# Expert choice from unscaled logits, and one-hot products in one pass on split rows

**Trace summary.** The page is one execution under the profiler, slowest core; times in us unless marked ns, Lnnn a source line. Parts: engine busy times, 40 slices in busy tenths (PEclk is TensorE's granted clock), DMA queues, the critical chain, the costliest instruction groups (busy, mean ns, idle before and its releaser), DMA issues.

```text
span 1988.0 us, 30487 instructions
## 1 busy us (share of the span) xinstructions
PE 1896.5 (95%) x11337; PEld 1665.2 (84%) x11337; DVE 1307.3 (66%) x1398; ACT 1098.8 (55%) x1291; POOL 158.5 (8%) x158
## 2 busy tenths in 40 slices
PE   6899999999999897999999999999999999999993
PEld 5688888889767676999989999989999989999983
DVE  6433323463455416888867888877988877898775
ACT  5322222353456424667666667666766667676563
POOL 1000000000000000111100111100111101011102
PEclk8999999999999898999999999999999999999997
DMA  6122421335000206899889898899888899888996
GB/s 213 64 75 81 141 85 56 114 107 189 1 1 1 64 1 210 305 310 307 281 299 330 304 310 311 279 305 329 308 306 309 292 315 321 309 307 306 303 310 229
DMA packets 242988, 431.74 MB, mean 217 GB/s; under 512 B 13728, under 2 KB 64976, under 8 KB 242832
## 3 DMA queue, kind: packets, MB, share of 16 engines
q1 hardware_dynamic: 237216, 415.22, 61.7%
q0 software_dynamic: 4544, 15.21, 2.1%
q10 hardware_dynamic: 1136, 0.06, 0.0%
HBM read 421.78 MB, written 12.78 MB: 219 GB/s over the span
## 4 chain that ended last, share of the span: by engine, by line
PE 91%; DVE 4%; DMA 2%; ACT 2%; issue 1%; POOL 0%; SPq 0%; POOLq 0%; DVEq 0%; ACTq 0%
PE psum L1814 24%; PE psum L1815 9%; PE psum L335 8%; PE psum L1833 8%; PE psum L336 8%; PE psum L337 8%; PE psum L1835 8%; PE psum L1834 8%; PE psum L1667 2%; PE psum L1634 1%; PE psum L1808 1%; PE psum L1595 1%; PE psum L1597 1%; PE psum L1596 1%; PE psum L1715 1%
## 5 line engine op out<-in xcount | busy, mean ns | idle before, releaser
L1203 DVE TENSOR_TENSOR mw_lo<-mw_raw,mw_hi 128x1024 fp32r<-128x1024 f32 x675 | 846.5, 1290 | 127.6 <-ACT mw_hi L811 121.2
L811 ACT ACTIVATE mw_hi<-mw_raw 128x1024 fp32r<-128x1024 f32 x675 | 691.9, 1055 | 208.9 <-DMA mw_raw<-in_moe_out_dram 111.7
L1814 PE MATMUL psum<-x_sel,mw_hi 128*128 128x288 f32 x1792 | 446.5, 340 | 4.3 <-DVE mw_lo L1203 3.1
L1815 PE MATMUL psum<-x_sel,mw_lo 128*128 128x144 f32 x1792 | 412.3, 230 | 0.0
L1814 PEld LDWEIGHTS psum<-x_sel,mw_hi 128*128 128x128 f32 x1792 | 338.0, 189 | 9.4 <-DVE mw_lo L1203 3.3
L1815 PEld LDWEIGHTS psum<-x_sel,mw_lo 128*128 128x128 f32 x1792 | 343.6, 192 | 2.3
L1814 PE MATMUL psum<-hid,mw_hi 128*128 128x288 f32 x896 | 229.2, 345 | 0.0
L1815 PE MATMUL psum<-hid,mw_lo 128*128 128x144 f32 x896 | 207.5, 232 | 0.0
L335 PE MATMUL psum<-hT_hi,w_hi 128*128 128x512 f32 x496 | 196.2, 396 | 9.6 <-DVE hT_lo L1035 7.7
L336 PE MATMUL psum<-hT_lo,w_hi 128*128 128x512 f32 x496 | 194.2, 392 | 0.0
L337 PE MATMUL psum<-hT_hi,w_lo 128*128 128x512 f32 x496 | 193.7, 391 | 0.0
(11 more groups left out here) (281 smaller groups left out, 2563.1 us busy)
## 6 DMA issues: line engine op xcount, KB each, us to landing
mw_raw<-in_moe_in_dram SPq DMA_DIRECT2D x448, 512.0 KB, 5.1
mw_raw<-in_moe_out_dram SPq DMA_DIRECT2D x224, 512.0 KB, 5.9
raw<-in_ffn_in_dram SPq DMA_DIRECT2D x22, 1024.0 KB, 5.1
raw<-in_w_kv_dram SPq DMA_DIRECT2D x8, 1024.0 KB, 5.5
raw<-in_ffn_out_dram SPq DMA_DIRECT2D x8, 768.0 KB, 4.8
raw<-in_ffn_out_dram SPq DMA_DIRECT2D x8, 640.0 KB, 4.3
raw<-in_w_q_dram SPq DMA_DIRECT2D x4, 1024.0 KB, 5.2
raw<-in_w_o_dram SPq DMA_DIRECT2D x4, 1024.0 KB, 6.1
```

The source lines that it names most:

```text
L811: act.activation(mw_hi[:, off % MR, :], mw_raw[:, off % MR, :], ACT.Copy).then_inc(m_hi, 1)
L1203: dve.tensor_tensor(mw_lo[:, off % MR, :], mw_raw[:, off % MR, :], mw_hi[:, off % MR, :].bitcast(F32), ALU.subtract).then_inc(m_lo, 1)
L1814: pe.matmul(both, whi, x, start=start_, stop=False, skip_group_check=True)
L1815: return pe.matmul(o[:, 0:NW], wlo, x[:, 0, :], start=False, stop=stop_, skip_group_check=True)
```

**Old kernel.**

| | before |
|---|---|
| median of 3 runs | 1989.08 us |
| profiled execution, its own time | 1989.61 us |
| its span | 1988.0 us |
| TensorE busy | 1896.5 us (95%) |
| VectorE busy | 1307.3 us (66%) |
| ScalarE busy | 1098.8 us (55%) |
| DMA, mean over the span | 217 GB/s |
| TensorE share of the chain that ended last | 91% |

**Computes.**

```python
h = rmsnorm(x, g_ffn[l])
logits = hf.astype(jnp.float32) @ w_router.astype(jnp.float32)     # (512, 8)
top_v, top_e = lax.top_k(logits, TOP_K)                            # TOP_K = 2
gates = jax.nn.softmax(top_v, axis=-1)
...                                                                # order the tokens by expert
xs = hf[tok_buf].reshape(n_blk, EXPERT_BLOCK, D)
g, u = jnp.split(xb @ w_in[e], 2, axis=-1)                         # per block, its expert's weights
ys = (jax.nn.silu(g) * u) @ w_out[e]
y = jnp.zeros_like(hf).at[tok_buf].add(ys * gate_buf[:, None])
```

**Patch.** The largest two logits are taken before `rstd_tok` is applied, which scales all eight of a token alike; only their difference is scaled, for the gate. The four per-block mask operations become one each, the ranks are one product with the triangle and four with ones, all in `F32R`. The normalised rows are split in `hr_hi` (ScalarE) and `hr_lo` (VectorE, and GpSimd for the first block of tokens), and picked by an unscaled one-hot `pick_1`. A token number is the sum of two parts, each its own column of `tok_r`.

```diff
             act.activation(rstd_tok[:, :], psum[:, 4, 0:TT], ACT.Sqrt, ...)
             keep_x2(DT - 1)
+            act.wait_ge(rstd_ready, 3)
+            act.wait_ge(x2_kept, DT)
+            act.activation(h_rows[:, 0, :], x2_rows[:, 0, :], ACT.Copy, scale=rstd_tok[:, 0:1]).then_inc(h_ready, 1)
+            for u in range(TT):
+                act.activation(hr_hi[:, u, :], x2_rows[:, u, :], ACT.Copy,
+                               scale=rstd_tok[:, u:u + 1]).then_inc(hr_hi_ready, 1)
             act.wait_ge(gap_ready, 1)
...
             for k in range(DT):
                 keep_x(0, k)
-                if k % 2:
+                if k % 2 and k > 1:
                     act.activation(h_rows[:, k // 2, :], x2_rows[:, k // 2, :], ACT.Copy, ...)
...
# GpSimd
+            pool.wait_ge(hr_hi_ready, 1)
+            pool.wait_ge(h_ready, 1)
+            pool.tensor_tensor(hr_lo[:, 0, :], h_rows[:, 0, :], hr_hi[:, 0, :].bitcast(F32), ALU.subtract)...
...
# VectorE
+            dve.wait_ge(logits_done, 1)
+            chained(dve.tensor_copy(logits[:, :, :], psum[:, 5, 0:TT * NE]...))
+            for t in range(TT):
+                i = dve.max(top_v[:, t, :], logits[:, t, :])
+            chained(i)
+            for t in range(TT):
+                i = dve.max_index(top_i[:, t, :], top_v[:, t, :], logits[:, t, :])
+            chained(i)
+            chained(dve.tensor_copy(top_f[:, :, :], top_i[:, :, :]))
+            dve.tensor_tensor(first[:, :, :], numbers, all_experts(top_f[:, :, 0:1]), ALU.is_equal)
+            chained(dve.tensor_tensor(second[:, :, :], numbers, all_experts(top_f[:, :, 1:2]), ALU.is_equal))
+            dve.tensor_tensor(chosen[:, :, :], first[:, :, :], second[:, :, :], ALU.add).then_inc(chosen_ready, 1)
             dve.wait_ge(root_ready, 3)
             dve.reciprocal(rstd_tok[:, :], rstd_tok[:, :]).then_inc(rstd_ready, 1)
+            chained(dve.tensor_tensor(gates[:, 3, :], top_v[:, :, 1], top_v[:, :, 0], ALU.subtract))
             dve.wait_ge(rstd_ready, 3)
-            ... (scale, max, max_index per block; first and second per block; chosen)
+            dve.tensor_tensor(gates[:, 0, :], gates[:, 3, :], rstd_tok[:, :], ALU.mult).then_inc(gap_ready, 1)
+            dve.wait_ge(chosen_ready, 1)
+            def row_lo(u):
+                dve.wait_ge(hr_hi_ready, u + 1)
+                dve.scalar_tensor_tensor(hr_lo[:, u, :], x2_rows[:, u, :], rstd_tok[:, u:u + 1],
+                                         hr_hi[:, u, :].bitcast(F32), ALU.mult, ALU.subtract).then_inc(hr_lo_dve, 1)
+            dve.wait_ge(x2_kept, DT)
+            row_lo(1)
...
             spread(rank, wide[:, :, :, :], 0, NE, pos[:, :, 0:NE])
-            (eight masks pick_r, one per block and part, times rstd_tok)
+            dve.tensor_tensor(pick_1[:, :, 0:NW], slot_1..., all_slots(0, NW), ALU.is_equal)
+            dve.tensor_tensor(pick_1[:, :, NW:], slot_1..., all_slots(1, NB), ALU.is_equal).then_inc(first_picks, 1)
+            row_lo(2)
+            row_lo(3)
...
# keep_info
-                dve.tensor_copy(tok_i[:, :], psum[:, 7, 0:3]).then_inc(tok_ready, 1)
+                dve.tensor_copy(tok_f[:, :, :], psum[:, 7, 0:6]...).then_inc(tok_kept, 1)
+                dve.wait_ge(tok_kept, s)
+                dve.tensor_tensor(tok_i[:, :], tok_f[:, :, 0], tok_f[:, :, 1], ALU.add).then_inc(tok_ready, 1)
...
# TensorE
             pe.wait_ge(chosen_ready, 1)
+            pe.matmul(psum[:, 5, 0:TT * NE]..., earlier[:, :], chosen[:, :, :], start=True, stop=True, ...)
             for u in range(TT):
-                pe.matmul(psum[:, 4, u * NE:(u + 1) * NE], earlier[:, :], chosen[:, u, :], start=u == 0, ...)
                 n = TT - u
-                i = pe.matmul(psum[:, 4, ...], ones[:, :], chosen[:, u:u + 1, :]...)
+                i = pe.matmul(psum[:, 5, ...], ones_r[:, :], chosen[:, u:u + 1, :]...)
...
-                        i = pe.matmul(psum[:, 7, b:b + 1], pick[:, u, c0:c0 + P], tok_of[:, u:u + 1], ...)
+                        i = pe.matmul(psum[:, 7, 2 * b:2 * b + 2], pick[:, u, c0:c0 + P], tok_r[:, u, :], ...)
...
             pe.wait_ge(first_picks, 1)
+            pe.wait_ge(hr_hi_ready, TT)
+            def picked(k, part, start_, stop_):
+                for u in range(TT):
+                    i = pe.matmul(psum[:, 6 + k % 2, 0:NX], part[:, u, k * P:(k + 1) * P], pick_1[:, u, :], ...)
+                return i
+            picked(0, hr_hi, True, False)
+            picked(1, hr_hi, True, False)
+            pe.wait_ge(hr_lo_dve, TT - 1)
+            pe.wait_ge(hr_lo_pool, 1)
             for k in range(DT):
                 if k >= 2:
                     pe.wait_ge(x_lo, k - 1)
-                for u in range(TT):
-                    i = pe.matmul(psum[:, 6 + k % 2, 0:NX], x2_rows[:, u, k * P:(k + 1) * P], pick_r[:, u, :], ...)
-                i.then_inc(x_t, 1)
+                    picked(k, hr_hi, True, False)
+                picked(k, hr_lo, False, True).then_inc(x_t, 1)
```

More of the change, by code:

```diff
@@ L171, in trunk @@
         g_row = at("g_row", [P, D], F32, o_rows + 3 * D * 4)
-        pick_r = at("pick_r", [P, TT, NX], F32, o_rows + 3 * D * 4)
-        pick = at("pick", [P, TT, NX], F32, o_rows + 6 * D * 4)
+        pick_1 = at("pick_1", [P, TT, NX], F32R, o_rows + 3 * D * 4)
+        pick = at("pick", [P, TT, NX], F32R, o_rows + 6 * D * 4)
+        hr_hi = at("hr_hi", [P, TT, D], F32R, o_xT)
+        hr_lo = at("hr_lo", [P, TT, D], F32R, o_lo + TT * D * 4)
         bh = at("bh", [P, CH], F32, o_rows + 6 * D * 4 + TT * NX * 4)
@@ L190, in trunk @@
         first, second = table("first", [P, TT, NE]), table("second", [P, TT, NE])
-        chosen, rank = table("chosen", [P, TT, NE]), table("rank", [P, TT, NE])
+        chosen, rank = table("chosen", [P, TT, NE], F32R), table("rank", [P, TT, NE])
         past, row = table("past", [P, TT, NE]), table("row", [P, TT, NE])
@@ L212, in trunk @@
         pos = const("pos", [P, TT, TC])
-        tok_of = const("tok_of", [P, TT])
+        tok_of = const("tok_of", [P, TT, 2])
+        tok_r = const("tok_r", [P, TT, 2], F32R)
         y_at = const("y_at", [P, 2, TT], I32)
@@ L219, in trunk @@
         e_iota = const("e_iota", [P, NE])
-        earlier = at("earlier", [P, P], F32, o_mask)
+        earlier = at("earlier", [P, P], F32R, o_mask)
+        ones_r = at("ones_r", [P, P], F32R, o_mask + P * 4)
         wr = const("wr", [P, DT, NE])
@@ L225, in trunk @@
         tok_i = const("tok_i", [P, 3], I32)
+        tok_f = const("tok_f", [P, 3, 2])
         ss = const("ss", [P, TT])
@@ L275, in trunk @@
             sem("gap_ready"), sem("gap_exp"), sem("chosen_ready"), sem("ranks_done"), sem("tables_ready"))
-        cleared = sem("cleared")
+        cleared, tok_step, tok_kept = sem("cleared"), sem("tok_step"), sem("tok_kept")
+        hr_hi_ready, hr_lo_dve, hr_lo_pool = sem("hr_hi_ready"), sem("hr_lo_dve"), sem("hr_lo_pool")
         m_landed = [sem(f"m_landed{k}") for k in range(MR)]
@@ L534, in _ @@
             pool.iota(e_iota[:, :], pattern=[[1, NE]], base=0, channel_multiplier=0, **f).then_inc(cleared, 1)
-            pool.iota(tok_of[:, :], pattern=[[P, TT]], base=0, channel_multiplier=1, **f).then_inc(cleared, 1)
+            pool.iota(tok_of[:, :, 0], pattern=[[P, TT]], base=0, channel_multiplier=0, **f).then_inc(tok_step, 1)
+            pool.iota(tok_of[:, :, 1], pattern=[[0, TT]], base=0, channel_multiplier=1, **f).then_inc(tok_step, 1)
+            pool.wait_ge(tok_step, 2)
+            pool.tensor_copy(tok_r[:, :, :], tok_of[:, :, :]).then_inc(cleared, 1)
             pool.memset(wait_holder[:, 1:2], 0.0).then_inc(mh_lo, 1)
@@ L541, in _ @@
                                pattern=[[1, P]], channel_multiplier=-1).then_inc(cleared, 1)
+            pool.memset(ones_r[:, :].bitcast(F32), 1.0).then_inc(cleared, 1)
             pool.wait_ge(o_added, DT)
             pool.memset(yT[:, :, NW:], 0.0).then_inc(cleared, 1)
+            pool.wait_ge(hr_hi_ready, 1)
+            pool.wait_ge(h_ready, 1)
+            pool.tensor_tensor(hr_lo[:, 0, :], h_rows[:, 0, :], hr_hi[:, 0, :].bitcast(F32),
+                               ALU.subtract).then_inc(hr_lo_pool, 1)
             def gather(s):
@@ L888, in _ @@
                 m_split_hi(0, n)
-            act.wait_ge(rstd_ready, 3)
-            act.wait_ge(x2_kept, DT)
             for k in range(DT):
                 keep_x(0, k)
-                if k % 2:
+                if k % 2 and k > 1:
                     act.activation(h_rows[:, k // 2, :], x2_rows[:, k // 2, :], ACT.Copy,
@@ L1175, in _ @@
                 dve.tensor_tensor(xT[:, d, :], xT[:, d, :], psum[:, d % 4 if d else 7, :], ALU.add).then_inc(o_added, 1)
+            dve.wait_ge(cleared, 5)
+            dve.wait_ge(logits_done, 1)
+            chained(dve.tensor_copy(logits[:, :, :], psum[:, 5, 0:TT * NE].rearrange("p (t e) -> p t e", e=NE)))
+            for t in range(TT):
[3 more added lines that the diff above has]
```

(54 more changed lines are left out.)

**Outcome.** The kernel now needs 0.82% less time.

The changed kernel takes 1973.66 us, the median of 4 runs (1969.52 to 1974.64), against 1988.38 us for the kernel before (4 runs): 14.7 us less, a ratio of 0.9918 with a 95% interval of 0.9902 to 0.9934. In a second comparison it took 1977.0 us (4 runs) against 1990.36 (7 runs), 13.4 less (0.9935, 0.9917 to 0.9953).

What follows compares the result with a forecast made beforehand. The prediction took TensorE to bound the kernel, busy 95% of the span, except in the routing prelude. Prelude 5 us plus token numbers 4.5 us gave 9.5 us less, 1979.5 us, range 1974 to 1986.

Steps and rivals of the forecast that it cites:

- The failed step: Expert stage, token numbers: half of 96 records in four rounds vanish, 48 x 0.11 = 5 us, of which 4.5 counted.
- The prelude: Routing work ahead of the expert stage, where TensorE sits idle and a serial chain sets the pace: 5 us gained.
- Experts chosen and ranks done earlier: Routing: chosen experts known at 738.5 instead of 741.72; rank products 1.3 us instead of 3.67, ending near 739.9.
- The table chain: Behind the ranks: starts only 2.5 us earlier, as VectorE's queue holds a 1.2 us residual behind ScalarE's copies, until near 742.9.
- The picks: Eight pick columns ahead of the expert stage: one-pass halves take a column from 2.15 us to near 1.4; 2.5 us counted.
- The rival of the prediction: Prelude: residual and copies delay the table chain, one-pass products no quicker, TensorE at 1.2 GHz; 1990; within 0.2% 0.08, slower 0.04.

**Why the prediction was too small.**

**The main cause.** The kernel became 14.7 us faster (13.4 in a repeat) where 9.5 was forecast, mainly because of the products for the token numbers. They come in four rounds in the expert stage, which TensorE bounds: 24 records in a row before, 12 after. With only this changed in the kernel before, it took 1978.35 us against 1987.86, 9.5 less. Of that, 5.4 us are the records, four rounds at 1.39 instead of 2.73 us. The other 4 are TensorE's clock behind the rounds: cutting the old rounds in three, with no record saved, took 3.8 us off. With 24 records of one or two columns in a row, the granted clock fell to 1.2 GHz for 3.4 to 6.8 us at the end of six of the twelve rounds in the three profiles that have such rounds; in the six profiles with 12 in a row, or three times 8 with expert products between them, it fell at the end of none of 24. The Trainium skill ("TensorE: Matmul & The Clock Gate", "Why this matters for your kernels") ties such falls to gaps in which TensorE is idle. This trace agrees for the prelude, where the clock was 0.50 through TensorE's wait of 6.2 us ahead of the picks, and differs at the rounds: there TensorE was recorded busy without a gap, and the measurement decides.

**The failed step.** The prediction priced the token numbers' products at 48 saved records of 0.11 us, 5 us, and counted 4.5; they were worth 9.5. The records were sized about right: 5.4 us measured. (The prediction gives 0.9 us for eight records from a row that shows 1.03; that row's length includes the whole of the last record, and 2.73 us for 24 bears out 0.11 apiece.) The term was mis-sized because it priced the rounds by their own duration only. The rest shows in the trace of the kernel before: the first interval between rounds is 296.2 us, 3.1 more than the undisturbed 293.1, with 6.8 us at half clock in it; the second is 2.2 more, of which 3.4 us at half clock explain at most 1.7. So this trace holds up to 4.8 us of lost clock, beside the 4 by the times.

Four kernels show that this isn't chance. The old rounds cut in three, with no record saved, took 3.8 us off the kernel before (0.9984, 0.9970 to 0.9997). With all of the change except the token numbers, the kernel was level with the kernel before (1.0002, 0.9987 to 1.0018); with its rounds cut in three as well, it was 9.8 us below it (0.9952, 0.9935 to 0.9968). The changed kernel with each one-pass round issued twice, 5.4 us of work, came back to 1988.18 us, level with the kernel before.

**The prelude: 5 us forecast, 4.0 in the traces.** It reaches from the last sums of squares, ahead of which the change leaves the work alone, to the first expert products. Counted from these sums, the fourth weight slice starts 3.1 us earlier, and 0.9 more comes behind it, where TensorE returned at 2.4 GHz instead of 1.2 in this pair of executions; in the repeat the stretch at half clock there was as long as before, 6.8 us. The whole stretch from the last sums to the first round, 245.9 us before, is 3.6 to 4.0 us shorter in all four profiles that have the new prelude as it is and rounds in one piece. The steps were of mixed worth:

- Experts chosen and ranks done earlier: right. From the start of the last sums to the mask of the chosen experts it took 2.5 us instead of 5.7, 3.2 less, as forecast. With VectorE's residual (its low part of the split rows) moved out of the way, the counts were read 3.9 us behind that start instead of 9.3, 5.5 less, also as forecast.
- The table chain was to start only 2.5 us earlier, held by that residual: it started 1.1 us earlier. The residual was there, as forecast, but took 2.34 us instead of 1.2, because GpSimd's residual of 2.35 us had begun 1.1 us ahead of it; later two of them took 2.47 us together. With the residual moved away, an operation on eight elements a partition took 2.27 us in its place. The Trainium skill ("SBUF — State Buffer", "Who interferes with whom") says that VectorE and GpSimd share a port pair, which an instruction that uses it holds to its end while the other engine waits; both rows agree.
- The picks, taken by one-pass products of split rows, were to gain 2.5 us: 2.0 measured (3.1 - 1.1). The forecast's own 2.15 and 1.4 us a column would make 6 for eight columns; it counted 2.5 without saying how. Only six columns gained: the third starts behind the first weight transfer and ScalarE's split of it, 14.2 us after the counts are read, against 13.8 before. The last six then take 8.9 us instead of 11.3. They ran at half clock at first, as feared: it was granted 0.50 up to 758 us and 0.73 in the next 5.

```profile
759.16 11.27 PE L1925 MATMUL psum<-pick_r,x_rows 128*128 128x272 f32 x48 [1.72 <-DVE x_sel L1209]
```

```profile
756.86 1.27 PE L1962 MATMUL psum<-pick,hr_hi 128*128 128x272 f32 x4 [4.35 <-DVE x_sel L1239]
```

(Start and length in us stand first: all of the last six columns before, the first part of the third column after.)

**The rival of the prediction**, 1990 us by a clock that stays low and a chain held up by the residual, had two true mechanisms but not their sizes: the low clock in the picks and the blocked port cost part of the gain, not all.

**What stays open.** The token numbers alone (9.5 us) and the rest alone (1.2) sum to 10.7, the whole change to 13.4 to 14.7. The rest of the change was worth 1.2 us with uncut two-pass rounds (its interval holds 0), 4 to 5 beside one-pass rounds, and 6 beside cut ones (9.8 less 3.8), although its prelude was 3.9 us shorter in the trace with uncut rounds too. In the kernels with the new prelude and rounds of 24 records, the mean granted clock of the runs was 0.968 to 0.976; with the old prelude and such rounds it was 0.972 to 0.979, and in those without such rounds 0.974 to 0.980. So the long rounds seem to cost more clock behind the new prelude than behind the old. Why, was not tried; part may be spread between chips. Why the clock fell behind only half of the long rounds is open as well, and so are waits of TensorE for gathered rows, up to 2.0 us each, in three of the four profiles with 12 records a round; the other five profiles have none. The 1.6 us by which the profiled execution was ahead before the change acts is not counted as its effect: the same place lay up to 10 us apart in the profiled executions of these kernels, which differ ahead of it by no more than a few small set-up operations on GpSimd.

**What to carry to other kernels.**

A long run of TensorE products with one or two columns, inside a stage that TensorE bounds, can cost more than its duration: look at the granted clock behind it, and shorten it or cut it into parts between wide products. When a residual or cast is put on GpSimd "off the path", look for a VectorE operation beside it whose time doesn't fit its size. And price a moved operation by where it sits in its engine's queue: the one residual ahead of the table chain held it by 4.3 us. Look then at what moves up: here another operation met GpSimd and lost 2.1 us of that, and the kernel's gain, 0.7 us, could not be told from noise.

**What the runs showed of the hardware.**

- The granted clock fell to 0.50 with TensorE recorded busy throughout, behind 24 records of one or two columns (2.73 us); behind rounds of 12 (1.39 us) or of three times 8 (0.95 us each) it never fell. It happened in half of the long rounds only, and the 288-column products of that stretch took 0.54 us instead of 0.34.
- A VectorE operation on 8 elements a partition, 0.17 us by itself, took 2.27 us beside a GpSimd subtraction of two 128x1024 operands (2.35 us).
- One-pass and two-pass records of one or two columns cost the same 0.11 us each; what a one-pass format saves there is their number.
